# Prologue of a two-layer hybrid diffusion backbone on 8 cores: modulation between the transposes, another order of loads and projection, h on two engines

### What is the reference?

```python
D_MODEL = 1024; DEPTH = 2
# per layer
sh1, sc1, g1, sh2, sc2, g2 = split(silu(cond) @ w_mod[l] + b_mod[l], 6)
h = x * (1 + sc1) + sh1
q, k, v, xb, xc = split(h @ w_in[l])        # 512 | 128 | 128 | 512 | 1024 columns
q, k = axial_rope(q), axial_rope(k)         # latent tokens; identity tables on context cores
attn = softmax([cached context keys | banded keys (|i-j| <= 128) | sink]) @ values
lru  = bidirectional RG-LRU of a width-4 depthwise convolution of xb
conv = silu(LayerNorm(depthwise conv 31 (a * sigmoid(g)))),  a, g = split(xc)
y = (sum over branches of sigmoid(h @ w_merge) * branch @ w_branch) @ w_out
x = LayerNorm(ALPHA * x + g1 * y)
x = LayerNorm(ALPHA * x + g2 * ConvFFN(x * (1 + sc2) + sh2))
```

### What does the change do?

Modulation matmuls of layer 0 are put between x's transposes (`FIRST`). POOL's program has calls of `pool_use` for the first modulation tiles between the loads of rope tables and mask, the one for the last behind `lruw`. In layer 0 ACT makes three of the eight pieces of each half of h and DVE five, with an event of its own, `h_dve`; what waited for all of h waits for both. The projection of layer 0 goes by weight tile (`BY_TILE`: tile 0 for both halves, then tile 1, then tile 2), that of layer 1 by half as before, and ACT's copies and DVE's ropes follow the same order.

```diff
+    H_ACT = 3
+    FIRST = ("x0", "m0", "x1", "x2", "x3", "x4", "x5", "x6", "m1", "x7", "m2", "m3")
+    BY_TILE = [(n, th) for j0, j1 in ((0, 4), (4, 6), (6, 10)) for th in range(2) for n in WIN_CHUNKS[j0:j1]]
+    BY_HALF = [(n, th) for th in range(2) for n in WIN_CHUNKS[:10]]
+    IN_ORDER = (BY_TILE, BY_HALF)
...
-                pe.wait_ge(h_ok, (l, 0, kc, th))
+                pe.wait_ge(h_dve if l == 0 and kc >= H_ACT else h_ok, (l, 0, kc, th))
...
     def pe_attn_in(pe, l):
-        for th in range(2):
-            for cname in WIN_CHUNKS[:10]:
-                pe_win(pe, l, cname, (th,), banks.turn8)
+        for cname, th in IN_ORDER[l]:
+            pe_win(pe, l, cname, (th,), banks.turn8)
...
     def pe_program(pe):
         banks.again()
-        for tb in range(8):
+        for what in FIRST:
+            j = int(what[1])
+            if what[0] == "m":
+                pe_mod(pe, 0, j)
+                continue
             for half in range(2):
...
         for l in range(DEPTH):
-            if l == 0:
-                for j in range(4):
-                    pe_mod(pe, 0, j)
             pe_attn_in(pe, l)
...
             act.wait_ge(by_act, ("xt", 4 * th + 3, 0))
-            for c in range(8):
+            for c in range(H_ACT):
...
     def act_attn(act, l):
-        for th in range(2):
-            act_attn_in(act, l, th)
+        for cname, th in IN_ORDER[l]:
+            act_attn_in(act, l, cname, th)
...
-        for th in range(2):
-            for name in ("kA", "q0", "q1", "q2", "q3"):
+        for name, th in IN_ORDER[l]:
+            if name[0] in "kq":
                 dve_rope(dve, l, name, th)
...
         dve_mod_a(dve, 0)
+        dve.wait_ge(mod_ok, (0, "A"))
+        for th in range(2):
+            dve.wait_ge(by_dve, ("xt", 4 * th + 3, 1))
+            dve.wait_ge(by_act, ("xt", 4 * th + 3, 0))
+            for c in range(H_ACT, 8):
+                dve.tensor_scalar(hT[:, c, tsl(th)], xT[:, c, tsl(th)], der[:, c:c + 1], ALU.mult, modT[:, 0, c:c + 1],
+                                  ALU.add).then_inc(h_dve, (0, 0, c, th))
...
         pool_weights(pool, NSLOT - 1)
+        pool_use(pool, ("mod", 0, 0))
         pool.dma_start(ropec[:], ropec_d).then_inc(ld["ropec"], 0)
         pool.dma_start(ropes[:], ropes_d).then_inc(ld["ropes"], 0)
+        pool_use(pool, ("mod", 0, 1))
+        pool_use(pool, ("mod", 0, 2))
         pool.dma_start(maskb[:], maskb_d).then_inc(ld["mask"], 0)
-        for j in range(4):
-            pool_use(pool, ("mod", 0, j))
         pool.wait_ge(identb_ok, 0)
         pool.wait_ge(ld["vecs"], 0)
...
             pool.dma_start(lruw[:], lruw_d[l]).then_inc(ld["lruw"], l)
-            pool.wait_ge(h_ok, (l, 0, 7, 1))
+            if l == 0:
+                pool_use(pool, ("mod", 0, 3))
+                pool.wait_ge(h_dve, (0, 0, 7, 1))
+                pool.wait_ge(h_ok, (0, 0, H_ACT - 1, 1))
+            else:
+                pool.wait_ge(h_ok, (l, 0, 7, 1))
...
         for l in range(DEPTH):
-            sp.wait_ge(h_ok, (l, 0, 7, 1))
+            if l == 0:
+                sp.wait_ge(h_dve, (0, 0, 7, 1))
+                sp.wait_ge(h_ok, (0, 0, H_ACT - 1, 1))
+            else:
+                sp.wait_ge(h_ok, (l, 0, 7, 1))
```

More of the change, by code:

```diff
@@ L430, in build_program @@
     h_ok = sig("h_ok")
+    h_dve = sig("h_dve")
     pre_act = sig("pre_act")
@@ L851, in pe_program @@
         banks.again()
-        for tb in range(8):
+        for what in FIRST:
[3 more added lines that the diff above has]
+                continue
             for half in range(2):
                 pe.wait_ge(ld["ident"], 0)
-                pe.wait_ge(xin_in[tb], 0)
-                ps = pe_bank(pe, ("xt", tb, half), banks.turn())
+                pe.wait_ge(xin_in[j], 0)
+                ps = pe_bank(pe, ("xt", j, half), banks.turn())
                 for q in range(4):
                     c = half * 4 + q
-                    ins = pe.transpose(ps[:, q * 128:(q + 1) * 128], XIN[tb][:, c * 128:(c + 1) * 128], ident[:])
-                ins.then_inc(grp, ("xt", tb, half))
+                    ins = pe.transpose(ps[:, q * 128:(q + 1) * 128], XIN[j][:, c * 128:(c + 1) * 128], ident[:])
+                ins.then_inc(grp, ("xt", j, half))
         for l in range(DEPTH):
-            if l == 0:
-                for j in range(4):
-                    pe_mod(pe, 0, j)
             pe_attn_in(pe, l)
@@ L949, in act_first_h, with act_attn_in @@
             act.wait_ge(by_act, ("xt", 4 * th + 3, 0))
-            for c in range(8):
+            for c in range(H_ACT):
                 act.activation(hT[:, c, tsl(th)], xT[:, c, tsl(th)], AF.Identity, bias=modT[:, 0, c:c + 1],
                                scale=der[:, c:c + 1]).then_inc(h_ok, (0, 0, c, th))
[L954 to L962, removed]
+    def act_attn_in(act, l, cname, th):
+        group = ("win", l, cname, th)
+        if cname[0] == "q":
+            return
+        act.wait_ge(grp, group)
+        if cname[0] == "x":
+            act.activation(xbpad[:, int(cname[2]), 2 * th:2 * th + 2, 2:2 + SEG], halves(PG(group)), AF.Copy).then_inc(by_act, group)
+        else:
+            act.activation((kraw if cname == "kA" else vraw)[:, tsl(th)], PG(group), AF.Copy).then_inc(by_act, group)
     def act_attn(act, l):
-        for th in range(2):
-            act_attn_in(act, l, th)
+        for cname, th in IN_ORDER[l]:
+            act_attn_in(act, l, cname, th)
         for name, tok in (("k", ktok), ("v", vtok)):
```

### Where does the old version spend its time?

How to read it: one execution, slowest core, us unless ns; L and a number is a source line. 1 busy time by engine, 2 the same in 40 slices (tenths; PEclk the granted TensorE clock), 3 DMA queues, 4 the chain that set the end, 5 groups by cost and what they waited for, 6 DMA issues and landing times.

```text
span 1405.4 us, 18977 instructions; the slowest of 8 cores (1394.4 to 1405.4 us)
## 1 busy us (share of the span) xinstructions
PE 1208.6 (86%) x6578; PEld 544.8 (39%) x6578; DVE 827.6 (59%) x1129; ACT 696.5 (50%) x844; POOL 262.9 (19%) x269
## 2 busy tenths in 40 slices
PE   4298976868999799999997986759999979999994
PEld 3143322323444244444443332224344434444443
DVE  2074757747444788883277565884544488886144
ACT  2327746635224766443363674665442676544253
POOL 1330022400000023331014002340000003333000
PEclk8599987989999899999999998799999989999997
DMA  9998635352345335442058861331435514653002
GB/s 207 157 118 143 111 61 99 82 104 46 68 86 102 60 62 101 94 79 42 0 105 112 136 113 21 81 74 28 79 68 98 93 24 95 118 102 52 11 1 120
DMA packets 63437, 117.82 MB, mean 84 GB/s; under 512 B 11184, under 2 KB 46448, under 8 KB 59504
## 3 DMA queue, kind: packets, MB, share of 16 engines
q0 software_dynamic: 46480, 95.10, 40.5%
q1 hardware_dynamic: 16864, 21.50, 5.5%
HBM read 196.01 MB, written 6.32 MB: 144 GB/s over the span
## 4 chain that ended last, share of the span: by engine, by line
PE 69%; DVE 11%; issue 8%; ACT 6%; DMA 4%; SPq 1%; POOL 0%; DVEq 0%; ACTq 0%; POOLq 0%
PE ps L144 68%; ACT sb_arena L150 4%; DVE sb_xT L153 3%; DVE sb_arena L153 2%; DMA sb_wsl<-w_in_ext 2%; DMA sb_arena<-x 2%; SPq L177 1%; DVE sb_arena L165 1%; ACT L150 1%; PE ps L147 1%; DVE sb_arena L171 1%; DVE sb_arena L159 1%; DVE sb_xT L159 1%; DVE sb_arena L168 1%; ACT sb_confT L150 1%
## 5 line engine op out<-in xcount | busy, mean ns | idle before, releaser
L144 PE MATMUL ps<-sb_hT,sb_wsl 128*128 128x512 bf16 x2752 | 628.3, 390 | 25.4 <-DMA sb_wsl<-w_in_ext 13.3
L144 PEld LDWEIGHTS ps<-sb_hT,sb_wsl 128*128 128x128 bf16 x2752 | 274.1, 100 | 377.4 <-issue 73.3
L159 DVE SCALAR_TENSOR_TENSOR sb_arena<-ps,sb_vecs,sb_arena 128x1020 f32<-128x1020 f32 x176 | 220.1, 1273 | 48.1 <-ACT sb_arena L150 48.1
L150 ACT ACTIVATE sb_arena<-ps,sb_vecs 128x1024 f32<-128x1024 f32 x104 | 123.6, 1190 | 151.6 <-PE ps L144 69.9
L159 DVE SCALAR_TENSOR_TENSOR sb_arena<-sb_arena,ps 128x512 f32<-128x512 f32 x96 | 65.4, 685 | 134.0 <-PE ps L144 133.9
L144 PE MATMUL ps<-sb_arena 128*128 128x512 bf16 (+7 forms) x608 | 124.2, 338 | 20.3 <-ACT sb_arena L150 15.3
L150 ACT ACTIVATE sb_arena<-ps,sb_hbm 128x512 f32<-128x512 f32 x96 | 65.6, 688 | 150.5 <-PE ps L144 150.3
L150 ACT ACTIVATE sb_arena<-ps 128x512 f32<-128x512 f32 (+4 forms) x140 | 88.0, 647 | 103.5 <-PE ps L144 93.9
L150 ACT ACTIVATE sb_arena<-sb_xT 128x512 bf16<-128x512 f32 x128 | 73.1, 621 | 129.0 <-DVE sb_xT L159 122.7
L177 POOL DMA_DIRECT2D sb_wsl<-wts x71 | 39.3, 553 | 486.5 <-PE ps L144 485.1
L159 DVE SCALAR_TENSOR_TENSOR sb_xT<-ps,sb_der,sb_xT 128x512 f32<-128x512 f32 x64 | 47.6, 749 | 121.7 <-PE ps L144 121.7
(11 more groups left out here) (109 smaller groups left out, 1307.4 us busy)
## 6 DMA issues: line engine op xcount, KB each, us to landing
sb_wsl<-wts POOLq DMA_DIRECT2D x30, 1024.0 KB, 8.7
sb_wsl<-w_mod POOLq DMA_DIRECT2D x24, 1024.0 KB, 11.4
sb_wsl<-wts POOLq DMA_DIRECT2D x16, 768.0 KB, 7.3
sb_upad<-sb_confT SPq DMA_DIRECT2D x128, 71.3 KB, 2.1
sb_wsl<-wts POOLq DMA_DIRECT2D x16, 384.0 KB, 6.6
sb_arena<-wts POOLq DMA_DIRECT2D x8, 704.0 KB, 11.3
sb_wsl<-wts POOLq DMA_DIRECT2D x8, 704.0 KB, 6.4
sb_arena<-x SPq DMA_DIRECT2D x8, 512.0 KB, 17.7
```

The lines of the kernel that those rows point to most:

```text
L144: return Ins(self.e and self.e.matmul(out, lhsT, rhs, start=start, stop=stop))
L150: return Ins(self.e and self.e.activation(out=out, in_=in_, func=func, **kw))
L159: return Ins(self.e and self.e.scalar_tensor_tensor(out=out, in0=in0, scalar=scalar, in1=in1, op0=op0, op1=op1))
```

### How long did it take before?

| | us |
|---|---|
| median of 3 runs | 1407.3 |
| the three runs | 1403.34, 1407.3, 1558.75 |
| span of the profiled execution, slowest core | 1405.4 |
| spans of the eight cores | 1394.4 to 1405.4 |
| PE busy | 1208.6 (86%) |
| DVE busy | 827.6 (59%) |
| ACT busy | 696.5 (50%) |
| POOL busy | 262.9 (19%) |
| share of the chain that ended last: PE, DVE, ACT, DMA | 69%, 11%, 6%, 4% |

### Faster or slower?

Run time stayed within half a per cent, down by 0.36%.

The kernel after the change takes 1399.55 us (median of 6 runs, 1398.53 to 1401.4); the kernel before, run beside it, 1404.32. The ratio is 0.9964, with an interval of 0.9952 to 0.9977: 3.2 to 6.7 us less, no change by the bound of 2%. A die (cores 0 to 3, or 4 to 7) whose mean granted clock in an execution was under 0.925 is left out of that mean; in e5 to e8 that is die 1 every time, so they have no ratio, and of the profiles only cores 4 to 7 are read in e4 and only cores 0 to 3 in e5 to e8 and e12.

What follows compares the result with a forecast made beforehand. PE's 160 projection matmuls were taken to wait for projection tile 0's DMA; the mask's move gains 4.2 us, every other edit 0: 1405.4 - 4.2 = 1401.2, said as 1401. Forecast 1397.5 to 1404.5 (0.62), range 1394 to 1407.

Steps and rivals of the forecast that it cites:

- POOL's order: POOL's load queue: with the mask behind projection tiles 0 and 1, tile 0 lands at 59.3, gaining 4.2 us.
- Modulation between the transposes: Prologue on PE: transposes at most 2 us late, covered by the wait for modulation tile 3; cost nothing.
- h on two engines: ACT and DVE: all of h by 55.5 to 58.5, ahead of tile 0; gives PE nothing by itself.
- The ck loads: SP's loads beside the last 0.8 to 3.8 us of projection tile 0: cost taken as 0, other bound 3.8.
- the late tile: Rival: projection tile 2, behind mask and lruw, stalls PE's 13th group, up to 12.4 us; 1406 to 1414, chance 0.09.
- The start and the ropes: PE starts projection at 59.65; DVE's ropes stall it 0 to 0.3 us, taken as 0.
- The sum: Slowest core: 1405.4 less 4.2 gives 1401.2 us, all other edits 0.
- the rival of another clock draw: Tail after first scores: a milder clock on the slowest core gives 1396; 1392 to 1397.5, chance 0.12.
- ck eats the gain: Rival: ck loads halve tile 0's queue, so it lands by 63.1, time 1405.0; 1404.5 to 1406, chance 0.10.
- The title's order: Rival: rope tables also behind projection tile 0, which lands another 3.0 us earlier, time 1398.2; chance 0.02.

Runs made afterwards that it cites:

- e5: The kernel after run once more, unchanged; no ratio, mean core span 4.2 us under the kernel before.
- e8: e7 with SP loading ck only when projection tile 2 is in; no ratio, mean core span 3.4 us under the kernel before.
- e4: Kernel after with all 16 pieces of h on ACT again; ratio 0.9987 to the kernel before.
- e12: e11 with projection tile 2 also issued ahead of mask and lruw; 1398.04 us, ratio 0.9951 to the kernel before.
- e2: Kernel after with the mask put back ahead of the projection tiles in POOL's order; ratio 1.0001 to the kernel before.
- e6: e1 plus ten one-column memsets on DVE ahead of the ropes; no ratio, mean core span 4.5 us under the kernel before.
- e10: e6 run again, on an undisturbed chip; ratio 0.9972 to the kernel before.
- e3: Kernel after with layer 0's projection by half again; ratio 1.0043 to the kernel before.
- e1: Kernel after with only POOL's order and projection by tile: all of h on ACT, modulation behind all transposes; ratio 0.9985 to the kernel before.
- e7: Kernel after with the rope tables issued behind projection tile 0; no ratio, mean core span 6.0 us under the kernel before.
- e11: e7 run again, on an undisturbed chip; ratio 0.9968 to the kernel before.
- e9: Kernel before plus three one-column memsets on DVE ahead of the ropes; ratio 1.001 to the kernel before.

### Why was the prediction right, and which term was mis-sized?

**POOL's order: right.** The first call issued nothing, the rope tables kept their place, and tile 0 came in at 59.05 (59.3 said), tile 1 at 62.8 (62.1). e2, e6 and e10 show that the gain is the mask's place, given the order by tile that e3 lacks: with it back in front nothing is left, and with these two parts alone all of it is there.

**Modulation between the transposes: right, nothing.** x1 starts at 21.20 (20.7), x7 at 36.53 (35.4), and m3's transfer covers it: it is multiplied at 48.95, not later than the 49.53 of before. e4 against e1 (0.9987, 0.9985) agrees with it.

**h on two engines: right, nothing by its own work.** Ten pieces in 4.65, 0.465 each (0.43 taken), end at 55.33 (55.5). Without it PE's mean start isn't later in runs of the same rounds: 58.1 in e6 and in e5. (It is 59.9 in e1, 59.7 in e4 and 58.5 in e10, of other rounds, against 58.9.) Core 1 of e10 shows a trap of the idle column:

```profile
50.48 11.38 ACT L150 ACTIVATE sb_hT<-sb_xT,sb_modT,sb_der 128x512 bf16<-128x512 f32 x16 [16.75 <-DVE sb_der L156]
...
57.95 8.32 PE L144 MATMUL ps<-sb_hT,sb_wsl 128*128 128x512 bf16 x25 [8.24 <-ACT sb_hT L150]
```

The row names ACT, but half 0 of h is done at 50.48 + 8 x 0.71 = 56.2, 1.8 us before PE goes on; of several waits it was the tile's that ended last.

**The ck loads: right for tile 0, missed for what is behind it.** The step was "I take 0", and against the late tile "the sum of these transfers doesn't depend on their order". The sum grew: on core 1 everything behind tile 0 took 82.25 - 59.05 = 23.2 us instead of 17.8, and tile 2 landed at 82.25, not at 77.1. Part of this is core 1 itself: the same sum on each of before's cores (lruw's landing less tile 0's, and the mask's 3.2 to 4.6) is 17.7 to 22.2 with a mean of 19.5, and core 1, from which the prediction worked, is the lowest. In after it is 19.3 to 23.3, mean 21.5, and 21.1 in e5. With ck issued behind ACT's h as before, the mean is 20.0 in e1, 19.5 in e4, 20.3 in e6 and 20.0 in e10, by the same working. (On e10's core 1 the two tiles of 1,024 KB are issued at 35.29 and 42.60 with a mean of 28.7; with tile 0 in at 57.95 - 0.35 = 57.6, that is 22.3 for tile 0 and 35.1 for tile 2, in at 77.7, 20.1 behind tile 0.) So 0.8 to 2.0 of the growth comes with the split: h was done 7.3 us earlier, and ck (from 62.75 to 55.47), cv (from 73.55 to 64.08) and behind it modulation tile 4 (from 76.53 to 67.08) with it. Of these only ck is priced by itself, in e8 against e7: 3.2 us on tile 2. In the DMA issues between 52 and 84 us, before and after:

```profile
sb_arena<-ck SPq DMA_DIRECT2D x1, 256.0 KB, 14.5
sb_arena<-ck SPq DMA_DIRECT2D x2, 128.0 KB, 13.3
sb_arena<-cv POOLq DMA_DIRECT2D x4, 64.0 KB, 3.8
```

```profile
sb_arena<-ck SPq DMA_DIRECT2D x1, 256.0 KB, 19.1
sb_arena<-ck SPq DMA_DIRECT2D x2, 128.0 KB, 23.0
sb_arena<-cv POOLq DMA_DIRECT2D x4, 64.0 KB, 13.4
```

Each of them takes longer. ck comes on SP's queue and takes its time from the tiles; cv is on POOL's own queue, behind them. e1, e4, e6, e8 and e10, with ck at its old place or later, have no wait for tile 2; the kernel after has one of 0.89 on core 1 and of 1.00 on core 3, where a slack of 5.4 was forecast, and in e5, the same kernel, no core has one. The Trainium skill (DMA: Bandwidth & Descriptors, "Queues, rings and completion order") has an engine take turns between queues with work. The prediction held the 6.8 us per MB beside ck against it; e8 against e7 agrees with it.

**The start and the ropes: right.** PE starts at 59.40 (59.65). DVE's last rope ends 35.85 behind that (36.8), and no bank stalls PE on core 1 (on core 5 one does, for 0.42). First scores at 100.47 (100.1): the late tile 2 is in this, the earlier start too.

**The sum: right for the prologue, too high for the slowest core.** 4.2 less was forecast. On core 1 the prologue gave 3.86, and the mean of the spans 4.0. The slowest span is 1397.4, not 1401.2, since core 1's tail is 4.2 shorter. That is the rival of another clock draw; it came in part. The measured median, 1399.55, lies in the forecast's own range. Two cores of eight had the second fall of the clock before and none has it after, which fits a slowest core that is milder; that this and not chance made the last 1.5 us isn't shown. In e5's rounds the mean core span is 4.2 less and the slowest of cores 0 to 3 is 5.6 less in the mean.

**The rivals.** ck eats the gain: not for tile 0; in e2, where ck lies beside nearly all of tile 0's stretch, that is 1.1 longer. Tile 2 late: it came at 0.9 of a possible 12.4, below the point where it decides. The title's order: not what the code does; made so, in e7 and e11, PE starts 2.7 to 3.5 earlier and the late tile takes part of it back, so that 1.8 of mean core span is left beside e5, and by the slowest core nothing (0.9968 against after's 0.9964), where the prediction gave it 3.0 more.

### What carries over to other kernels?

On a queue that always has work, what counts for a transfer is what stands in front of it; move the load that is needed last behind the weights, and then order the consumer by tile, or the next tile takes the gain back, as in e3. When work is made faster, list what waits for its end: here transfers that nobody needed yet came forward and slowed the tile that was needed. And where a part is undone to price it, keep the number of instructions on its engine, or compare the stages far behind it, before 2 us are put down to the part. When differences are smaller than the spread of the slowest core, the mean of all cores over all executions tells versions apart that the slowest core can't, as e12 and after here.

### What did the runs show of the hardware?

DVE pauses for 0.46 us between two of its own instructions, with no other engine named, at a place that moves with the number of instructions ahead of it: three more in the kernel before put it into the first LayerNorm of layer 0 on all eight cores of e9, ten more take it out again in e10. The kernel before has three such pauses, on all eight cores ahead of the same DVE instructions (the 860th, 638th and 432nd from the end). What makes the pause is open; only its place was moved. On all 20 cores read that have it in that LayerNorm, PE's work comes up to 0.35 us later there and a second fall of the granted clock follows (0.66 instead of 1.00 between 483 and 488 us on core 5 of e1), at a price of up to 1.7 us of matmuls; of 68 cores without it 10 have that fall. Why so small a shift decides it is open.

Small loads issued late on POOL's queue can land ahead of a large one issued long before: cv, issued from 64.08 to 67.1, lands 13.4 later, by about 80, where projection tile 2, issued at 44.20, lands at 82.25.
